# Unread matmuls ahead of TensorE's waits in a hybrid mLSTM / HGRN2 layer on eight cores

**Trace summary.** One profiled execution on the slowest core, in us unless ns is written; L12 is line 12 of the kernel. 1 busy time (PEld: TensorE's weight loads), 2 busy tenths in 40 slices (PEclk: granted clock), 3 DMA queues, 4 the chain that ended last, 5 costly groups with the idle time before them and its releaser, 6 DMA issues.

```text
span 1224.2 us, 22378 instructions; the slowest of 8 cores (1212.1 to 1224.2 us)
## 1 busy us (share of the span) xinstructions
PE 942.8 (77%) x5354; PEld 503.4 (41%) x5354; DVE 685.5 (56%) x1610; ACT 537.4 (44%) x1134; POOL 375.5 (31%) x456
## 2 busy tenths in 40 slices
PE   3989888887678877889978778867673778777777
PEld 2446444433334433344544445444341444444333
DVE  4333555554256665373366776667434578788525
ACT  3553555554454441435564554555334333342033
POOL 5111222223214445102023423333311355555400
PEclk9898999998789887999998898998876899898889
DMA  9271122211059223632533432344311755322743
GB/s 215 64 122 35 36 35 35 36 35 22 14 76 138 44 39 109 201 132 73 97 55 72 104 89 58 71 102 92 68 38 41 156 124 126 105 88 91 134 147 155
DMA packets 78807, 106.36 MB, mean 87 GB/s; under 512 B 4731, under 2 KB 63739, under 8 KB 78558
## 3 DMA queue, kind: packets, MB, share of 16 engines
q0 software_dynamic: 16960, 39.85, 20.9%
q1 hardware_dynamic: 61726, 65.08, 17.3%
HBM read 117.78 MB, written 26.98 MB: 118 GB/s over the span
## 4 chain that ended last, share of the span: by engine, by line
PE 45%; DVE 19%; issue 16%; ACT 10%; POOL 3%; POOLq 2%; DVEq 2%; DMA 2%; ACTq 1%; SPq 0%
PE bank L649 20%; PE bank L634 5%; PE bank L695 5%; DVE s_AC L1567 3%; PE bank L744 2%; PE bank L681 2%; POOLq L303 2%; DVE s_t1t L1450 1%; DVE s_SG L1620 1%; PE bank L457 1%; DVE s_t1t L1455 1%; POOL s_SQ L1873 1%; DVE s_Cst L1489 1%; DVE s_CF L1397 1%; ACT s_A L1034 1%
## 5 line engine op out<-in xcount | busy, mean ns | idle before, releaser
L649 PE MATMUL bank<-s_xnT,s_wr 128*128 128x384 bf16 (+1 forms) x1920 | 437.5, 381 | 92.5 <-DVE s_XA L1550 25.7
L649 PEld LDWEIGHTS bank<-s_xnT,s_wr 128*128 128x128 bf16 x1920 | 190.3, 105 | 274.7 <-issue 160.5
L1093 ACT ACTIVATE s_Stt<-s_SG,s_Rt 128x128 f32<-128x128 f32 x120 | 48.2, 401 | 204.0 <-DVE s_SG L1620 194.3
L1873 POOL TENSOR_TENSOR s_SQ<-s_Oh 128x384 bf16<-128x384 f32 (+1 forms) x40 | 38.2, 955 | 199.6 <-ACT s_Oh L1105 193.8
L1620 DVE SCALAR_TENSOR_TENSOR s_SG<-s_SG,s_Rt,bank 128x128 f32<-128x128 f32 x128 | 43.9, 343 | 75.7 <-PE bank L748 44.1
L1826 POOL DMA_DIRECT2D s_wr<-w_seq x60 | 35.4, 590 | 158.7 <-PE bank L649 109.4
L744 PE MATMUL bank<-s_Stt,s_QMf 128*128 128x128 f32 x240 | 58.9, 330 | 10.0 <-ACT s_Stt L1093 9.4
L1864 POOL TENSOR_TENSOR s_QMf<-s_QS,s_A 128x512 f32<-128x512 bf16 (+2 forms) x40 | 45.5, 1143 | 65.2 <-ACT s_Rt L1047 51.7
L1567 DVE TENSOR_TENSOR_SCAN s_AC<-s_msk,s_A 128x384 f32<-128x384 bf16 (+1 forms) x40 | 42.3, 1058 | 40.6 <-ACT s_A L1034 40.5
L1236 ACT ACTIVATE s_junk<-s_Y 128x512 bf16<-128x512 f32 x34 | 21.4, 629 | 99.2 <-DVE s_Y L1773 98.2
L1884 POOL TENSOR_TENSOR s_On<-s_Oh,s_ssh 128x384 bf16<-128x384 f32 (+1 forms) x40 | 38.2, 967 | 80.7 <-ACT s_ssh L1118 60.0
(11 more groups left out here) (266 smaller groups left out, 2017.5 us busy)
## 6 DMA issues: line engine op xcount, KB each, us to landing
s_wr<-w_seq POOLq DMA_DIRECT2D x60, 512.0 KB, 6.3
s_Y<-x SPq DMA_DIRECT2D x17, 512.0 KB, 8.9
y<-s_Y SPq DMA_DIRECT2D x17, 512.0 KB, 2.7
s_Sst<-sS SPq DMA_DIRECT2D x16, 512.0 KB, 5.8
sSo<-s_Sst SPq DMA_DIRECT2D x16, 512.0 KB, 4.6
s_Cst<-sC SPq DMA_DIRECT2D x16, 512.0 KB, 4.2
sCo<-s_Cst SPq DMA_DIRECT2D x16, 512.0 KB, 3.1
s_xtO<-x SPq DMA_DIRECT2D x9, 512.0 KB, 5.1
```

The lines of the kernel that those rows point to most:

```text
L649: m = e.matmul(banks[b][:, 0:n], lhsT=wr[:, slot, k, :], rhs=xnT[:, k, c0:c0 + n], start=k == 0, stop=k == 7)
L1093: e.activation(func=AF.Copy, out=Stt[i % 2][:], in_=SG[:, h, :], scale=Rt[h % 2][:, i:i + 1]).then_inc(*a_tile.up(p, h, i, "St"))
L1873: e.tensor_tensor(out=SQ[:, 0:t1 - t0, :], in0=Oh[:, o:o + t1 - t0, :], in1=Oh[:, o:o + t1 - t0, :], op=ALU.mult).then_inc(*g_post.up(p, h ...
```

**Old kernel.**

| what | value |
|---|---|
| time, median of 3 (lowest, highest) | 1226.79 us (1226.19, 1226.81) |
| profiled execution: span of the slowest core (core 5) | 1224.2 us |
| spans of the 8 cores | 1212.1 to 1224.2 us |
| mean granted TensorE clock of core 5 | 0.896 |
| TensorE matmul busy | 942.8 us (77%), 5354 instructions |
| VectorE busy | 685.5 us (56%) |
| ScalarE busy | 537.4 us (44%) |
| GpSimd busy | 375.5 us (31%) |
| chain that ended last | TensorE 45%, VectorE 19%, issue 16%, ScalarE 10% |

**Computes.**

```python
xn = rmsnorm(x, g_norm)
proj = xn @ w_in                     # 1024 x 7168
xm, zm, om, fh, qh, ih, zh = split(proj)
# mLSTM
xc, conv_new = causal_conv(xm, conv_buf, conv_w, conv_b); xc = silu(xc)
q, k, v = per head xc @ w_q, xc @ w_k, xm @ w_v
gates = concat(q, k, v) @ w_gate + b_gate
ig, lf = gates[..., :4], log_sigmoid(gates[..., 4:])
hm, C1, n1, m1 = mlstm_scan(q * M_DK ** -0.5, k, v, ig, lf, C0, n0, m0)
hm = (layernorm(hm) * m_ln * sigmoid(om) + m_skip * xc) * silu(zm)
# HGRN2
logf = log(lb + (1 - lb) * sigmoid(fh)); kh = (1 - lb) * sigmoid(-fh); qs = silu(qh)
oh, S1 = hgrn2_scan(qs, kh, ih, logf, S0)   # S_t = diag(f_t) S_{t-1} + k_t v_t^T, o_t = S_t^T q_t
oh = rmsnorm(oh) * h_norm * silu(zh)
y = rmsnorm(x + concat(hm, oh) @ w_out) * g_final
```

**Patch.** A new helper `idle` issues n matmuls of the identity by a constant mask into a PSUM bank. Nothing reads their results: the next real group on these columns begins with start=True and overwrites them. They are put before the waits for the normalised tiles of pass 0 (3 of 512 columns), before the first projection of the gate stage (12), between the first query and key projections in pass 1 (6 each), before the wait for the gate tokens (6), before the output of slot 3 of each HGRN head in pass 0 (8 of 128 columns), and in slots 3, 4 and 6 of each HGRN head in pass 1 (5 of 512, 384 and 512). Banks needed for this are claimed earlier: the gate tokens' bank before the first projection, and the HGRN output bank of units 1 and 2 in pass 1 ahead of the slot's filler projections.

```diff
--- before.py
+++ after.py
@@ -408,6 +408,11 @@
                     e.wait_ge(*free[0].at(*free[1:]))
                 return b
 
+            def idle(b, c0, c1, n):
+
+                for _ in range(n):
+                    e.matmul(banks[b][:, c0:c1], lhsT=identb[:], rhs=msk64[:, 0:c1 - c0], start=True, stop=True)
+
             def fold():
                 e.wait_ge(*d_fold.at())
                 b = hbank(ringD, ("fold",), v_fold, "GI")
@@ -423,8 +428,10 @@
                 m.then_inc(*p_fold.up())
 
             def norm(p, i):
+                b = hbank(ringX, ("norm", p, i), v_norm, p, i, "xnT")
+                if p == 0:
+                    idle(b, 0, 512, 3)
                 e.wait_ge(*v_norm.at(p, i, "xsb"))
-                b = hbank(ringX, ("norm", p, i), v_norm, p, i, "xnT")
                 for k in range(8):
                     m = e.transpose(out=bbf(b)[:, k * 128:(k + 1) * 128], in_=xsb[p][i % 2][:, k * 128:(k + 1) * 128], identity=identb[:])
                 m.then_inc(*p_norm.up(p, i))
@@ -463,7 +470,8 @@
                     m.then_inc(*p_gate.up(p, "IF", u))
 
             def gate_tokens(p):
-                b = hbank(ringG, ("tokS", p), v_gate, p, "tokS")
+                b = ringG.of("tokS", p)
+                idle(b, 0, 512, 6)
                 e.wait_ge(*a_gate.at(p, "T3"))
                 for i in range(tiles(p)):
                     for qi, Q in enumerate((T1, T3)):
@@ -575,9 +583,13 @@
                 nu = len(units(p))
                 if p == 1:
                     conv_rows()
+                b = hbank(ringG, ("tokS", p), v_gate, p, "tokS")
+                idle(b, 0, 512, 12)
                 zo(p, 0, 1, "o")
                 for u in range(nu):
                     qk(p, 0, u)
+                    if p == 1 and u < 2:
+                        idle(b, 0, 512, 6)
                 gate_tokens(p)
                 for i in range(tiles(p)):
                     tok(p, 0, i)
@@ -732,10 +744,12 @@
                 cs = slice(i * 128, (i + 1) * 128)
                 hc = slice(h * 128, (h + 1) * 128)
                 first = p == 0 and i == 0
-                if i == t0:
+                if i == t0 and (p == 0 or i == 0):
                     hbank(ringO, ("o", p, h, u), a_tile, p, h, "Oh", u)
                 bo = ringO.of("o", p, h, u)
                 oc = slice((i - t0) * 128, (i - t0 + 1) * 128)
+                if p == 0 and i == 3:
+                    idle(bo, 384, 512, 8)
                 e.wait_ge(*v_tile.at(p, h, i, "AT"))
                 m = e.matmul(banks[bo][:, oc], lhsT=ATsb[i % 2][:], rhs=vtok[:, i, hc], start=True, stop=first)
                 if not first:
@@ -795,6 +809,11 @@
                             hs_update(h - 1, s)
                         if p == 1 and s == 5:
                             hs_scores(h)
+                        if p == 1 and s in (3, 6):
+                            hbank(ringO, ("o", 1, h, s // 3), a_tile, 1, h, "Oh", s // 3)
+                            idle(ringO.of("o", 1, h, s // 3), 0, 512, 5)
+                        if p == 1 and s == 4:
+                            idle(ringO.of("o", 1, h, 1), 128, 512, 5)
                         for kind, u in fillers(p, h, s):
                             if kind == "x":
                                 xm(p, h, u)
```

**Effect.** Change in run time: +0.43%.

The changed kernel took 1231.56 us (median of 10 runs, 1230.2 to 1235.83) against 1226.98 us; the ratio is 1.0043, 95% interval 1.0029 to 1.0058: slower by about 0.4%. Averaged over its cores a run took 1224.7 us (10 runs) against 1219.3 us (29 runs of the kernel before), so all cores lost, not just the slowest one. Ratios, intervals and averages over cores leave out executions in which the cores of one die ran at a clearly lower clock (5 of 34 of the kernel before).

A forecast was written before the change was run, and what follows sets the result against it. It took TensorE, busy 77% at an average clock of 0.896, to lose time behind waits; 5 + 5 + 1.5 + 4 = 15 us, cut to 11 as VectorE may catch much, gave 1216 us, range 1203 to 1229.

The forecast's parts named there:

- four terms: First-pass HGRN 5 us, gate stages 5, the start 1.5, second-pass HGRN 4, all gains from TensorE holding full clock.
- this price: Second-pass HGRN, slots 3 and 4: matmuls back at full clock give back 1.6 us a head.
- a discount on the sum: VectorE, 80 to 95% busy in parts of the HGRN heads, catches much of the 15 us, so 11 us is taken.
- its low clock "stays": Second-pass HGRN, slot 5: the 3.89 us wait for the query activation gets no filler, so its low clock stays.
- The step on slot 6: Second-pass HGRN: five fillers stand where matmuls follow without a wait, up to 1.1 us lost a head.
- strongest way to the other side: Fillers hold no clock, slot 6 adds 1.1 us in eight heads, half-speed fillers overrun waits: 1236 us; chance of slower 0.16.
- First-pass HGRN: Heads 0 to 4, wait for masked scores: eight 128-column fillers hold the clock, 1.6 us each, 5 us in all.
- Gate stages: Work behind the waits, such as the first projection, runs at full clock: about 2 us first pass, 3 us second.
- this chain sets the end: Gate stages: the ScalarE and VectorE chain sets the end, so only the work behind the wait gains.
- The start: Start of the kernel: fillers give another 1 to 2 us, entered as 1.5 in the sum.

**Why the prediction was wrong.**

The prediction was 1216 us, faster by 11 us; the kernel took 1231.56 us against 1226.98 (ratio 1.0043). The prediction's four terms, which come to 15.5 us where it writes 15, are judged one by one below; fillers are the unread matmuls of the change, and a slot is one tile's turn in an HGRN head. The main cause is in the HGRN heads of the second pass: with these heads put back and every other filler kept, the kernel took 1226.67 us, ratio 0.9997. The stage took 306.0 us in the changed kernel and 299.3 us before.

**The cause outright.** The fillers of slots 3 and 4 kept TensorE at full clock for some 3 us more a head where nothing waits for it, and the drop to 1.2 GHz then fell into slot 5, where the end of the slot hangs on TensorE. Time at 1.2 GHz went from 3.95 to 0.96 us a head in slot 3 and from 3.65 to 5.62 us in slot 5. Slot 3 stayed 7.12 us long. Slot 5 grew from 8.14 to 8.65 us: over seven heads 3.6 us, with 0.8 us in slot 6, and 2.5 us in the last head.

**Why slots 3 and 4 gave nothing back.** The prediction took 1.6 us a head from matmuls that would run at full clock. They did: in the head looked at sixteen took 2.76 us, 4.37 before. But the next projection, in slot 5, waits for the query activation of ScalarE, and it started 13.3 to 13.4 us after the opening of slot 3 (mean of heads 0 to 6, all cores) in every kernel compared, whether slot 3 had 4 us or 1 us at 1.2 GHz. VectorE was busy 8.88 us in those two slots in each head looked at, and ScalarE, once VectorE had let it go, started that activation 5.4 us later before and 5.3 us later in the changed kernel (mean of heads and cores). TensorE, done sooner, waited longer (4.62 us for 3.60). The step that failed is this price: 1.6 us a head where 0 came back. The prediction saw that VectorE was 80 to 95% busy in parts of the heads, and took it for a discount on the sum; with ScalarE behind it, it was the whole answer.

**Why slot 5 got dearer.** In all 448 slots 5 of heads 0 to 6 (the kernel before, the changed one and six variants, eight cores) the length goes with the clock: 6.39 us on average where it had none at 1.2 GHz (87 slots), 8.31 us with 3 to 3.6 us of it (223 slots), 9.09 us with over 6.5 us (125 slots). The kernel before had over 6.5 us in 9 of its 56 slots, the changed one in 37. Part of the difference in length is only where the border between slots falls, since slot 4 was 3.00, 2.61 and 2.39 us long in these three groups; slots 3 to 5 together took 16.6, 18.1 and 18.4 us. With like heads compared, they grew by 0.3 us for each us at 1.2 GHz in slot 5, and by less than 0.1 us for each in slot 3 or 4. From the start of its projection to the end of the slot it took 4.59 us before and 5.13 us in the changed kernel. The prediction had left this slot alone, as its low clock "stays"; it rose by 2.0 us a head. A wait without fillers doesn't keep its clock state when the waits ahead of it change. The check from the other side: slot 5 alone filled, nothing else, gave 1.96 us at 1.2 GHz there, a stage of 295.7 us, and 1222.67 us in all against 1226.52 (ratio 0.9982, 0.9954 to 1.001: the slowest core's time only hints at the gain; the average over cores, 1216.0 against 1219.0 us with standard errors of 0.6 and 0.4, shows it).

The Trainium skill's page TensorE: Matmul & The Clock Gate (Terms) puts the penalty of throttled time at that time multiplied by one minus the clock's share, half of it at 1.2 GHz. By that rule, an estimate, 3.0 us less in slot 3 and 2.0 us more in slot 5 would gain 0.5 us a head. The runs show a loss of 0.6 us a head, because the rule's half is paid only where TensorE sets the pace: next to none in slot 3, some 0.3 us per us in slot 5.

**The step on slot 6** was not the main cause. The prediction charged up to 1.1 us a head for fillers that stand in front of work without a wait. In heads 0 to 6 slot 6 went from 3.90 to 4.01 us: two waits just behind it, of 0.59 us for the query activation and up to 0.79 us for the mixed tile, took most of it up; in the changed kernel the first is gone and little is left of the second. Only in the last head did slot 6 cost its 1.0 us, and slot 3 another 1.1 us. Without slot 6's fillers the kernel was no faster (ratio to the kernel before 1.0068, 1.0041 to 1.0096). The prediction's strongest way to the other side named this cost, and that overrunning fillers would hold no clock; the sign came out as it said, by another mechanism: the clock was held, in the wrong slot.

**First-pass HGRN**, forecast at 5 us if eight short fillers in a wait hold the clock, 1.6 us a head: 0 (239.8 us before and after). Two steps failed. The clock didn't hold: eight fillers took 0.61 us of a wait that stayed idle 1.46 us more, and the group behind still took 3.57 us. And the price was wrong: with 30 fillers (1.84 us) the low clock left slots 3 to 5 altogether, and the heads went from 30.31 to 29.92 us, 0.4 us each and not 1.6, because the next waits for VectorE took up the rest. The last head, which has no such wait, lost 1.6 us.

**Gate stages**, forecast at 5 us from work behind the waits at full clock: in the profile the stretch from the last mask to the token transposes was 0.6 us longer in the first pass and 2.3 us shorter in the second, and little of that comes from the fillers. The time at 1.2 GHz fell from 10.2 to 5.2 us and from 32.4 to 19.3 us. But from the last matmul of the gate sums (it feeds the stage's ScalarE and VectorE chain) to the first token transpose it took 24.0 us in the first pass and 41.7 us in the second, before and after. The prediction said that this chain sets the end; the step that failed is that faster projections beside it would still bring time. Of the second pass's 2.3 us, 1.8 lie between the last mask and the gate sums, ahead of these fillers (5.4 us before, 3.6 us in the changed kernel, 5.2 us without slot 6's fillers), and 0.5 is the transposes (2.05 to 1.55 us), the one part that gained. In the first pass the transposes grew by 0.3 us, with 3.08 us of the wait ahead of them idle after its fillers, and one core's gate sums ran at 1.2 GHz (8.8 us for 7.1, 0.2 us on average). **The start**, forecast at 1 to 2 us: 30.9 us to the last normalised tile against 31.2, and nothing behind it.

**Open.** Between the last mLSTM mask of the first pass and the first HGRN mask of the second, where there are no fillers, the changed kernel and the one with the second-pass HGRN heads restored took 126.3 and 126.1 us against 124.8. The time at 1.2 GHz in that stretch rose too, from 10.3 to 12.9 and 13.0 us, so the drop may have moved here as well; no run isolates this. That the clock's drop falls in slot 5 once slot 3 is filled is shown by counts; how it comes about isn't taken apart further.

**What to carry to other kernels.**

Before filling a wait, ask what the work behind it gains: measure from an event ahead of the wait to the first matmul behind the next one. If that distance doesn't shrink when the matmuls between run faster, the low clock there is free and should be left, since the drop may move to where TensorE sets the pace. Put the fillers in the one wait whose followers are on the path, inside the wait, and leave out the iterations (here the last head) that don't have it; judge by the length of that slot together with its neighbours and not by the mean clock, which rose here from 0.897 to 0.908 as the kernel slowed.

**What the runs showed of the hardware.**

The granted clock has a third level here. In three of eight profiled executions two neighbouring cores ran the last output projection at 0.81. In the changed kernel they were cores 6 and 7 (from 1181 us on, for 49 and 46 us). Core 6, then core 5 of the same die, PEclk being the number after the five engines' busy times:

```profile
1180.00:1230.00 50.00, 45.99 (x175) 18.99 (x175) 20.27 (x30) 14.66 (x45) 0.00 (x0) 0.81 0.27 103
```

```profile
1180.00:1220.00 40.00, 38.11 (x177) 17.10 (x175) 18.41 (x29) 13.96 (x41) 0.00 (x0) 1.00 0.26 103
```

From the last mLSTM mask to the end these two took 90.1 and 88.2 us, the other six 77.1 to 79.5, and so one of them is the slowest core of that profile (1234.3 us). The others were the kernel without slot 6's fillers (cores 6 and 7 again) and the one with slot 5 alone filled (cores 0 and 1), which was the fastest of all, so it isn't shown to follow the change. How often it came in executions that weren't profiled isn't known. The 6.7 us lost in the second-pass HGRN heads lie ahead of it.

The Trainium skill's page TensorE: Matmul & The Clock Gate (Seeing it yourself) tells of a peak-current limiter that takes a whole die to 13/16 of the clock, 81%, once three of its cores run dense matmuls. The level agrees with the 0.81 here. The extent doesn't: core 5 of the same die kept 1.00 in the same stretch, at 38.11 us of matmuls in 40, and in five of eight profiles no core had it although all eight ran this stage; here the measurement decides.
